# Turning the dense gate and up products: weights held by TensorE, 256 tokens streamed

### Which function is being tuned?

```python
def swiglu(x, w_gate_up, w_down):
    gu = x @ w_gate_up                  # (256, 1024) @ (1024, 5632)
    g, u = jnp.split(gu, 2, axis=-1)
    return (jax.nn.silu(g) * u) @ w_down  # (256, 2816) @ (2816, 1024)
...
hn = rms_norm(h, ffn_norm[i])
h = h + swiglu(hn, dense_w_gate_up[i // 2], dense_w_down[i // 2])
```

### What does the change do?

The gate/up product of the dense stage is turned: now a block of 128x128 weights is held and all 256 tokens stream. The host lays a block's two units out by side (one unit has all of gate, the other all of up, each with eight chunks of 256 columns). The result has hidden columns on the partitions and tokens along the free axis, which is the layout that the down product takes, so `dense_turn` is gone. The norm factor is now one value per column; it is spread over the partitions once, by a matmul of ones with two diagonal matrices, and VectorE multiplies it into gate before silu and into silu's result after it. ScalarE's silu runs once per block on 128x512 in place of twice on 128x256.

```diff
-                        nc.scalar.activation(silu[:, t, :], ps[:, gate_bank(b, t), 0:256], ACT.Silu,
-                                             scale=rstd[:, 2 + t:3 + t]).then_inc(silu_done, 1)
...
+                    act.wait_ge(gate_normed, b + 1)
+                    nc.scalar.activation(silu_out, gate_in, ACT.Silu).then_inc(silu_done, 1)
...
+                    act.wait_ge(hid_done, b + 1)
+                    if b >= 2:
+                        act.wait_ge(used, DENSE_U + down_unit(b - 2) + 1)
+                    nc.scalar.activation(hid_hi[:, b % 2, :, :], hid_t, ACT.Copy).then_inc(hid_hi_made, 1)
...
+            dve.wait_ge(rstd_made, 2)
+            for t in range(T):
+                nc.vector.tensor_scalar(rstd_diag[:, t, :], ident, rstd[:, 2 + t:3 + t], None, ALU.mult).then_inc(diag_made, 1)
...
-                    for t in range(T):
-                        dve.wait_ge(silu_done, T * b + t + 1)
-                        if b >= 1 and t == 0:
-                            dve.wait_ge(hid_turned, b)
-                        nc.vector.scalar_tensor_tensor(hid[:, t, :], ps[:, gate_bank(b, t), 256:512], rstd[:, 2 + t:3 + t], silu[:, t, :],
-                                                       ALU.mult, ALU.mult).then_inc(hid_done, 1)
+                    dve.wait_ge(used, DENSE_U + gate_up_unit(b, 0) + 1)
+                    nc.vector.tensor_tensor(gate_in, gate_ps(b), by_token, ALU.mult).then_inc(gate_normed, 1)
+                    if b:
+                        lo(DENSE_U + gate_up_unit(b, 1) + AHEAD)
+                    dve.wait_ge(silu_done, b + 1)
+                    nc.vector.tensor_tensor(silu_scaled, silu_out, by_token, ALU.mult).then_inc(silu_normed, 1)
+                    dve.wait_ge(silu_normed, b + 1)
+                    dve.wait_ge(used, DENSE_U + gate_up_unit(b, 1) + 1)
+                    nc.vector.tensor_tensor(hid_t, up_ps(b), silu_scaled, ALU.mult).then_inc(hid_done, 1)
...
-            def dense_turn(n):
-                pe.wait_ge(hid_done, T * (n + 1))
-                if n >= 2:
-                    pe.wait_ge(hid_lo_made, n - 1)
-                for c in range(2):
-                    for t in range(T):
-                        at_col = c * SEQ + t * P
-                        mm = pe.transpose(ps[:, 6 + n % 2, at_col:at_col + P], hid[:, t, c * P:(c + 1) * P], ident)
-                mm.then_inc(hid_turned, 1)
+            def dense_columns(dst, wh, wl, j, chunks):
+
+                for c in chunks:
+                    cols = slice(c * SEQ + j * P, c * SEQ + (j + 1) * P)
+                    mm = mm3(dst, wh[:, cols], wl[:, cols], x_hi[:, c, :], x_lo[:, c, :], c == 0, c == KC - 1)
+                return mm
+
+            def dense_gate_up(b):
+
+                wh, wl = split_of(DENSE_U + gate_up_unit(b, 0))
+                if b >= 2:
+                    pe.wait_ge(gate_normed, b - 1)
...
+                    for j in range(2):
+                        mm = dense_columns(gate_ps(b, j), wh, wl, j, range(KC))
+                mm.then_inc(used, 1)
+                wh, wl = split_of(DENSE_U + gate_up_unit(b, 1))
+                if b >= 2:
+                    pe.wait_ge(hid_done, b - 1)
...
+                for j in range(2):
+                    mm = dense_columns(up_ps(b, j), wh, wl, j, range(KC))
+                    if b == 0 and j == 0:
+                        spread_rstd()
+                mm.then_inc(used, 1)
+
+            def spread_rstd():
+
+                pe.wait_ge(diag_made, T)
+                for t in range(T):
+                    mm = pe.matmul(ps[:, 0, t * P:(t + 1) * P], ones, rstd_diag[:, t, :], start=True, stop=True)
+                mm.then_inc(rstd_spread, 1)
...
-                                mm = mm3(ps[:, gate_bank(b, t), :], x_hi[:, c, toks], x_lo[:, c, toks],
-                                         wh[:, k * HALF:(k + 1) * HALF], wl[:, k * HALF:(k + 1) * HALF], c == 0, c == KC - 1)
```

More of the change, by code:

```diff
@@ L244, in trunk @@
         probT = scratch[:, 4 * LOG:6 * LOG].rearrange("p (b n) -> p b n", b=2)
+        gate_in = scratch[:, 1024:1536].rearrange("p (j t) -> p j t", j=2)
+        silu_out = scratch[:, 0:512].rearrange("p (j t) -> p j t", j=2)
+        silu_scaled = scratch[:, 1536:2048].rearrange("p (j t) -> p j t", j=2)
+        hid_t = scratch[:, 512:1024].rearrange("p (j t) -> p j t", j=2)
+        rstd_diag = scratch[:, 2048:2304].rearrange("p (t n) -> p t n", t=T)
+        rstd_rows = masks[:, 0:SEQ]
         silu = scratch[:, 0:512].rearrange("p (b n) -> p b n", b=2)
@@ L320, in trunk @@
             "f_step", "f_exp", "f_ln", "f_cum", "f_out", "f_landed", "ones_made"))
-        gu_tile0, silu_done, hid_done, hid_turned, hid_hi_made, hid_lo_made = (sem(n) for n in (
-            "gu_tile0", "silu_done", "hid_done", "hid_turned", "hid_hi_made", "hid_lo_made"))
+        silu_done, hid_done, hid_turned, hid_hi_made, hid_lo_made = (sem(n) for n in (
+            "silu_done", "hid_done", "hid_turned", "hid_hi_made", "hid_lo_made"))
         down_half, added = sem("down_half"), sem("added")
+        diag_made, rstd_spread, rstd_ready = sem("diag_made"), sem("rstd_spread"), sem("rstd_ready")
+        gate_normed, silu_normed = sem("gate_normed"), sem("silu_normed")
         route_step, route_exp, route_cum = sem("route_step"), sem("route_exp"), sem("route_cum")
@@ L408, in trunk, with gate_ps, up_ps @@
         TAILS = [b for b, (kind, _) in enumerate(BLOCKS) if kind in WIDTH]
-        def gate_bank(b, t):
-            return (6 if b == 0 else 4) + t
+        def gate_ps(b, j=None):
+            if b == 0:
+                return ps[:, 6:8, 0:SEQ] if j is None else ps[:, 6 + j, 0:SEQ]
+            full = ps[:, 4 + 2 * (b % 2 == 0), :]
+            return full.rearrange("p (j t) -> p j t", j=2) if j is None else full[:, j * SEQ:(j + 1) * SEQ]
+        def up_ps(b, j=None):
+            if b == 0:
+                return ps[:, 2:4, 0:SEQ] if j is None else ps[:, 2 + j, 0:SEQ]
+            full = ps[:, 5 + 2 * (b % 2 == 0), :]
+            return full.rearrange("p (j t) -> p j t", j=2) if j is None else full[:, j * SEQ:(j + 1) * SEQ]
         def block_ready(eng, b, t):
@@ L722, in _ @@
                     use(DENSE_U + gate_up_unit(b, 0))
[L723 to L730, removed]
-                    use(DENSE_U + gate_up_unit(b, 1))
-                    for t in range(T):
[L733 to L738, removed]
-                        nc.scalar.activation(silu[:, t, :], ps[:, gate_bank(b, t), 0:256], ACT.Silu,
-                                             scale=rstd[:, 2 + t:3 + t]).then_inc(silu_done, 1)
+                    use(DENSE_U + gate_up_unit(b, 1))
+                    act.wait_ge(gate_normed, b + 1)
+                    nc.scalar.activation(silu_out, gate_in, ACT.Silu).then_inc(silu_done, 1)
                 if 1 <= b < FB - 1:
                     use(DENSE_U + down_unit(b - 1))
+                if b < FB:
+                    act.wait_ge(hid_done, b + 1)
+                    if b >= 2:
+                        act.wait_ge(used, DENSE_U + down_unit(b - 2) + 1)
+                    nc.scalar.activation(hid_hi[:, b % 2, :, :], hid_t, ACT.Copy).then_inc(hid_hi_made, 1)
             use(DENSE_U + down_unit(FB - 2))
@@ L779, in silu_moe @@
                 moe_used(act, expert_unit(n, "gate_up", 1))
-                act.wait_ge(hid_done, T * FB + n - 1)
+                act.wait_ge(hid_done, FB + n - 1)
                 nc.scalar.activation(silu[:, n % 2, :], ps[:, 2 + n % 2, 0:256], ACT.Silu).then_inc(silu_done, 1)
@@ L784, in hid_moe @@
                 n = blocks[-1]
-                act.wait_ge(hid_turned, turn_count(n))
+                act.wait_ge(hid_turned, turn_count(n) - FB)
                 if n >= 2:
@@ L1095, in _ @@
             blocks(B_OUT_A)
+            dve.wait_ge(rstd_made, 2)
+            for t in range(T):
+                nc.vector.tensor_scalar(rstd_diag[:, t, :], ident, rstd[:, 2 + t:3 + t], None, ALU.mult).then_inc(diag_made, 1)
+            by_token = rstd_rows.unsqueeze(1).to_broadcast([P, 2, SEQ])
             for b in range(FB + 1):
@@ L1099, in _ @@
                     lo(DENSE_U + gate_up_unit(b, 0) + AHEAD)
[L1100 to L1106, removed]
-                    for t in range(T):
-                        dve.wait_ge(silu_done, T * b + t + 1)
-                        if b >= 1 and t == 0:
-                            dve.wait_ge(hid_turned, b)
-                        nc.vector.scalar_tensor_tensor(hid[:, t, :], ps[:, gate_bank(b, t), 256:512], rstd[:, 2 + t:3 + t], silu[:, t, :],
-                                                       ALU.mult, ALU.mult).then_inc(hid_done, 1)
+                    if b == 0:
+                        lo(DENSE_U + gate_up_unit(b, 1) + AHEAD)
+                        dve.wait_ge(rstd_spread, 1)
+                        nc.vector.tensor_copy(rstd_rows, ps[:, 0, 0:SEQ]).then_inc(rstd_ready, 1)
+                        dve.wait_ge(rstd_ready, 1)
```

(64 more changed lines are left out.)

### What does the profiler show before the change?

How to read it: one execution, slowest core, us unless ns; L and a number is a source line. 1 busy time by engine, 2 the same in 40 slices (tenths; PEclk the granted TensorE clock), 3 DMA queues, 4 the chain that set the end, 5 groups by cost and what they waited for, 6 DMA issues and landing times.

```text
span 1262.2 us, 16174 instructions
## 1 busy us (share of the span) xinstructions
PE 1229.8 (97%) x5838; PEld 1020.2 (81%) x5838; DVE 944.0 (75%) x1060; ACT 841.1 (67%) x853; POOL 235.0 (19%) x118
## 2 busy tenths in 40 slices
PE   6999999999999997999999999999999999999996
PEld 5888888888888886888888888888888888888885
DVE  5697553333454556999889889889889989889896
ACT  5537554444367655777777777777777777777775
POOL 5572255555434210200000000000000000000010
PEclk9999999999999988999999999999999999999998
DMA  7443469655434209899999999999999999999990
GB/s 273 159 167 118 155 246 305 212 200 184 165 120 167 103 1 379 307 424 422 404 382 365 400 394 344 408 389 349 415 383 350 408 385 376 382 374 358 409 366 36
DMA packets 55245, 371.80 MB, mean 295 GB/s; under 512 B 6512, under 2 KB 6784, under 8 KB 12800
## 3 DMA queue, kind: packets, MB, share of 16 engines
q1 hardware_dynamic: 51968, 359.21, 74.5%
q0 software_dynamic: 3168, 11.54, 2.2%
q10 hardware_dynamic: 32, 0.02, 0.0%
HBM read 355.52 MB, written 15.20 MB: 294 GB/s over the span
## 4 chain that ended last, share of the span: by engine, by line
PE 93%; ACT 3%; DVE 2%; issue 1%; DMA 0%; POOL 0%; SPq 0%; ACTq 0%; DVEq 0%
PE ps L1465 28%; PE ps L1467 28%; PE ps L1466 28%; PE ps L1608 2%; PE ps L1780 2%; ACT w_hi L535 1%; PE ps L1618 1%; PE ps L1571 1%; PE ps L1488 1%; PE ps L1754 0%; PE ps L1632 0%; PE ps L1631 0%; ACT x_hi L568 0%; PE ps L1630 0%; PE ps L1670 0%
## 5 line engine op out<-in xcount | busy, mean ns | idle before, releaser
L1167 DVE TENSOR_TENSOR w_lo<-raw,w_hi 128x2048 fp32r<-128x2048 f32 x261 | 594.9, 2291 | 70.2 <-ACT w_hi L766 69.8
L766 ACT ACTIVATE w_hi<-raw 128x2048 fp32r<-128x2048 f32 x261 | 499.0, 1919 | 74.2 <-PE ps L1467 73.9
L1465 PE MATMUL ps<-w_hi,x_hi 128*128 128x512 f32 x1152 | 459.0, 398 | 4.0 <-POOL w_lo L1361 2.3
L1467 PE MATMUL ps<-w_hi,x_lo 128*128 128x512 f32 x1152 | 451.5, 392 | 0.0
L1466 PE MATMUL ps<-w_lo,x_hi 128*128 128x512 f32 x1152 | 450.7, 391 | 0.0
L1465 PEld LDWEIGHTS ps<-w_hi,x_hi 128*128 128x128 f32 x1152 | 217.9, 189 | 47.7 <-issue 3.1
L1467 PEld LDWEIGHTS ps<-w_hi,x_lo 128*128 128x128 f32 x1152 | 217.5, 189 | 46.7
L1466 PEld LDWEIGHTS ps<-w_lo,x_hi 128*128 128x128 f32 x1152 | 218.2, 189 | 43.4
L1361 POOL TENSOR_TENSOR w_lo<-raw,w_hi 128x640 fp32r<-128x640 f32 (+2 forms) x70 | 176.8, 2529 | 254.2 <-ACT w_hi L535 254.1
L879 DVE TENSOR_TENSOR w_lo<-raw,w_hi 128x1408 fp32r<-128x1408 f32 (+3 forms) x73 | 134.0, 1843 | 108.7 <-ACT w_hi L535 108.7
L535 ACT ACTIVATE w_hi<-raw 128x2048 fp32r<-128x2048 f32 (+2 forms) x73 | 133.9, 1851 | 62.3 <-PE ps L1467 39.6
(11 more groups left out here) (205 smaller groups left out, 757.6 us busy)
## 6 DMA issues: line engine op xcount, KB each, us to landing
raw<-moe_stream SPq DMA_DIRECT2D x264, 1024.0 KB, 7.5
raw<-pre_stream SPq DMA_DIRECT2D x67, 1024.0 KB, 4.9
xs<-y_sb SPq DMA_DIRECT2D x16, 512.0 KB, 8.6
xhat<-xs POOLq DMA_DIRECT2D x7, 512.0 KB, 13.0
ys<-y_sb POOLq DMA_DIRECT2D x7, 512.0 KB, 8.7
h<-x SPq DMA_DIRECT2D x1, 1024.0 KB, 4.8
out<-xhat SPq DMA_DIRECT2D x4, 256.0 KB, 3.3
cst<-consts SPq DMA_DIRECT2D x1, 600.0 KB, 9.0
```

The costliest lines, as they stand in the source:

```text
L766: nc.scalar.activation(w_hi[:, (PRE + m) % SPLIT, :], raw_at(s, UNIT), ACT.Copy).then_inc(hi_made, 1)
L1167: nc.vector.tensor_tensor(w_lo[:, i, :], raw_at(s, UNIT), w_hi[:, i, :].bitcast(F32), ALU.subtract).then_inc(lo_made_dve, 1)
L1465: pe.matmul(dst, xh, wh, start=first, stop=False)
L1467: return pe.matmul(dst, xl, wh, start=False, stop=last)
```

### How fast was the old version?

| what | value |
|---|---|
| median of three runs | 1262.31 us (1260.92 to 1262.86) |
| profiled execution, its own time | 1264.02 us |
| its span in the profile | 1262.2 us |
| TensorE (PE) busy | 1229.8 us, 97% of the span |
| weight loads of TensorE (PEld) busy | 1020.2 us, 81% |
| VectorE (DVE) / ScalarE (ACT) / GpSimd (POOL) busy | 944.0 / 841.1 / 235.0 us |
| share of the chain that ended last | PE 93%, ACT 3%, DVE 2%, issue 1% |
| mean record of a 128x512 matmul from x_hi (L1465) | 398 ns |
| mean record of its 128x128 weight load | 189 ns |
| mean granted clock of TensorE | 0.989 of full speed |

### What did the forecast say?

The prediction took TensorE to bound the dense stage; -4.9 us (transposes), +5.5 (twice as many gate/up matmuls) and +0.4 (spread) gave +1.0 us, so 1263.3 us, 8 times in 10 within 1258.5 to 1272.

### Did it help?

New time over old: 1.0034, so close to no change.

| | before | after |
|---|---|---|
| median of ten runs each, same chip | 1262.34 us | 1265.97 us (1264.42 to 1268.30) |
| span of the profiled execution | 1262.2 us | 1266.2 us |
| ratio, with its 95% interval | | 1.0034 (1.0026 to 1.0043) |
| dense stage, from its first gate/up matmul to the first transpose behind its last down product | 184.95 us | 188.42 us |

A forecast was written before the change was run, and what follows sets the result against it.

The forecast's parts named there:

- only TensorE's own instructions count: Dense stage: TensorE is busy for all 16.00 us of a 16 us stretch; the other engines and DMA have room.
- The chain of operations behind a product: VectorE's scale, silu, scale, multiply, split: about 4 us, behind the next block's 11 us gate/up product, so costing nothing.
- The gain from the transposes: Dense stage: removing the transposes saves 0.44 us a turn, 4.9 us for 11 turns.
- The distance of the new matmuls: Gate/up: 1056 matmuls of 256 columns start an estimated 0.1185 us apart, 125.1 us in all, 5.5 us more.
- the narrow block's distance: Nearest known form, 256 tokens streamed past 72 held columns: starts every 0.117 us, which alone gives 123.6 us, 4.0 more.
- The old distance itself: Gate/up before: 528 matmuls of 512 columns taken to start 0.2265 us apart, 119.6 us in all.
- The spread: Two matmuls that spread the norm factor, added once in the dense stage: an estimated 0.4 us.
- the forecast of about no change: Whole kernel: terms sum to +1.0 us; chances 0.15 faster, 0.48 same, 0.37 slower.
- The strongest way to end slower: Gate/up: a 128-column load not fully hidden, distance 0.128 us, 1056 matmuls 135.2 us, kernel 1273 us; no chance of its own.

### Why the prediction held in its range, and why its likeliest time was 2.7 us too low

The main cause of the measured lengthening: TensorE sets the time of the dense stage, and a matmul there, with a load of 128 columns ahead of it, costs about 13 ns beyond its streamed columns, at 512 columns (0.2267 us against 0.2133 of streaming at the granted 2.4 GHz) as at 256 (0.1199 against 0.1067). The turned product streams the same number of columns in twice as many matmuls, 1056 for 528, and pays 6.9 us for that. With nothing but the matmuls of the kernel before cut in two, tokens still held and transposes still there, the kernel took 1268.93 us in place of 1261.92, 7.0 us more, with the same distance of 0.1198 us. The removal of the transposes gave back 5.3 us and the spread of the norm factor took another 1.5; these two are read from the traces, and moving the spread gave back 1.1 us of the latter. The 13 ns are a measured sum for full loads at these two widths, not a constant of a matmul, as the last point below shows.

Point by point:

- That only TensorE's own instructions count was right. It was busy for the whole of a 16 us window after the change too, and VectorE's rise from 6.45 to 10.23 us in that window cost nothing. The chain of operations behind a product was put at 4 us; in the one looked at, VectorE ends 5.8 us behind the product (209.50 against 203.67 us), and TensorE needs the result only at 220.65.
- The gain from the transposes was put at 4.9 us and is 5.3 us (0.48 us for each of 11). The prediction read it only as far as the second matmul behind the transposes.
- The distance of the new matmuls was put at 0.1185 us, a little above the 0.117 us of narrow blocks that hold 72 columns. It is 0.1199 us. That term, +5.5 us in the prediction, is +6.9 us: 1.4 us of the miss. The step that failed is the carrying over of the narrow block's distance with an allowance of 1.5 ns. The distance of the old matmuls, which also hold 128 columns, would have served better here: their 13 ns beyond the columns, set beside 256 columns, give 0.1199 us. The old distance itself, 0.2265 us, was read between two starts of the down product; the old gate/up matmuls start 0.2267 us apart, which is 0.1 us in the sum.
- The spread was put at 0.4 us and costs 1.5 us: 1.1 us of the miss. The prediction counted the two matmuls, an estimate for which it named no row and which comes out (0.37 us to the next start once they do not wait), and not when their input is made. VectorE makes the diagonals behind a 3.04 us weight split in its queue, and TensorE waits 0.9 us for them. With the spread moved to the end of the first block's gate/up product the wait was gone and the stage 1.12 us shorter; the kernel then took 1264.40 us, 0.18% above before.
- The down product was not in the sum. It takes 5.47 us in place of 5.44, 0.3 us over ten.
- From +1.0 us in the prediction, these four corrections (-0.4, +1.4, +1.1, +0.3) lead to +3.4 us; the stage became 3.47 us longer and the median 3.6 us. So the forecast of about no change was wrong by its size, 0.08% for 0.34%. It missed a slower kernel, though the time lies in the stated range.
- The strongest way to end slower, a 128-column load that is not fully hidden at a distance of 0.128 us, was the right place to look and too large. With 128 tokens streamed in place of 256 the distance fell only to 0.1111 us, and loads of 128 columns in attention, with 65 columns streamed, follow each other at 0.11 us too: by both, the load is about as long as the stream of 256 (0.1067 us). With 64 columns held in place of 128 the distance was 0.1134 us in nine of eleven products and still 0.1207 us in the 120 matmuls behind the spread. So at 256 columns a part of the 13 ns, up to 6.5 ns, goes with the load; in the kernel before, at 512 columns, half the load saved nothing (0.230 us). In those nine products the doubling cost nothing (10.89 us for 96 matmuls, 10.88 for the 48 of before), so in them the added time went away with half of the load. Yet a product that holds only 16 columns and streams 256 starts every 0.1136 us, no closer than with 64. Why the excess with full loads is the same 13 ns at either width, and what decides between 0.1134 and 0.1207 us, stays open.

The Trainium skill, "TensorE: Matmul & The Clock Gate", section "Back-to-back issue gap", gives N/2.4 + 2.5 ns for the isolated gap between two warm matmuls of N columns. By it the doubling would have cost an estimated 528 x 2.5 ns = 1.3 us, and the change would have come out ahead. The traces of this kernel do not agree: in its rounded float32 format and with a weight load ahead of every matmul, the excess is 13 ns at both widths, and the measurement decides. The same page, section "LDWEIGHTS (loading the stationary operand)", puts a load at its columns / 1.2, which is 107 ns for 128; the run with 128 streamed tokens, at 111 ns, nearly agrees.

### What carries over to other kernels?

Where TensorE has no gaps, price a new shape by starts per matmul: take the distance between two starts at a known width, subtract the columns at the granted clock, and multiply what is left (here 13 ns, with 128 columns held at both widths) by the number of matmuls that the new shape adds; then set it against what the shape removes (here 0.48 us of transposes per block, against 0.63 us of added matmuls). The remainder is of use only while the held width stays and the stream is not shorter than the load: with 64 or 16 columns held, 7 ns were left at 256 streamed, and with 128 streamed the distance was 0.1111 us in place of the 0.066 us that 13 ns would give. A one-off preparation on another engine is priced by its place in that engine's queue, not by its length: here 0.67 us of work on the diagonals became a wait of 0.9 us, because a weight split stood ahead of it.

### What did the hardware show that was not expected?

Two of VectorE's operations with both inputs in SBUF took three times as long when they came while GpSimd was at work. The same subtraction of 128x512 (L1130, after) took 2.07 us while GpSimd's split was under way, and 0.69 us without it; the timeline of both engines around each:

```profile
205.93 3.01 POOL L1379 TENSOR_TENSOR w_lo<-raw,w_hi 128x640 fp32r<-128x640 f32 x1 [2.17 <-ACT w_hi L553]
207.43 2.07 DVE L1130 TENSOR_TENSOR hid_lo<-scratch,hid_hi 128x512 fp32r<-128x512 f32 x1
```

```profile
179.70 0.69 DVE L1130 TENSOR_TENSOR hid_lo<-scratch,hid_hi 128x512 fp32r<-128x512 f32 x1 [0.70 <-ACT hid_hi L750]
```

A multiplication of the same size with one input in PSUM took 0.69 us though GpSimd was at work:

```profile
181.54 3.02 POOL L1379 TENSOR_TENSOR w_lo<-raw,w_hi 128x640 fp32r<-128x640 f32 x1 [3.81 <-ACT w_hi L553]
183.04 0.69 DVE L1118 TENSOR_TENSOR scratch<-ps,masks 128x512 f32<-128x512 f32 x1
```

The slow subtraction ends at 209.50, 0.56 us behind the end of GpSimd's instruction at 208.94, as if it had only then begun to run. The other operation, the scaling of silu's result (L1122), also took 2.07 us in most blocks. Before the change the subtraction read PSUM and took 0.69 us (median 692 ns). Here it cost nothing, since the down product that needs it starts at 220.65. The Trainium skill, "SBUF — State Buffer", section "SBUF: two separate sides", says that a VectorE operation with two SBUF inputs and a GpSimd operation that reads SBUF exclude each other for a whole instruction; this trace agrees.

The other surprise is the clock: with matmuls of 128 columns in the dense stage and a wait of 1.5 us among them, the granted clock fell to 0.50 (1.2 GHz) from about 172.4 to 199.7 us though PE's records showed no idle time there, and the kernel with less to compute ran longer (1269.91 us). Neither half of it did this alone: with 64 columns held and 256 streamed a wait of 1.3 us in the same place left the clock at 1.00, and the later products of 128 streamed columns, without a wait, ran at 1.00 too. It was seen in one run, and what brought it about was not separated further.
